# Expert choice of a routed layer made in three parts by token tile, with the work that the first gathers do not read put behind the indices

## The diff under test

The choice of experts (routed) is made in three parts: tile 0, tiles 1 and 2, tile 3. The first part stands in VectorE's order between the normalisation of tile 2 and the adds of tile 3. Places, at_slot and the lists (placed) are made in two parts: tiles 0 to 2, then tile 3; only the sums of places wait for the last tile's one-hot rows. TensorE makes the logits of tile 0 after g = 4 instead of after g = 5. ScalarE makes both copies of the last turned tile. Gathers are released by idx, and what they do not read (idy, the list places destu, the counts, the weights wsel) is computed behind it; the wait for idx is the last of GpSimd's waits. The fill of ones_b moves from GpSimd in the first block to VectorE at the start of the second. Some buffers change places in SBUF.

```diff
-                nc.gpsimd.memset(ones_b[:], 1.0).then_inc(r_fl, 1)
-                pool.wait_ge(e_o, MX_HEADS)
+                pool.wait_ge(e_mm, 2 * T)
                 for b in range(2):
                     nc.gpsimd.memset(xs[b][:], 0.0).then_inc(r_fl, 1)
-                pool.wait_ge(r_fl, 5)
+                pool.wait_ge(r_fl, 4)
                 pool.wait_ge(r_fw, 16)
-                pool.wait_ge(r_idx, 1)
                 pool.reg_mov(last_x, N - 1)
                 for b in range(2):
                     pool.wait_ge(s_xw[b], 16 * T // 2)
+                pool.wait_ge(r_idx, 1)
...
                 def logits(t):
                     if t == 0:
                         pe.wait_ge(r_c, 64)
-                    pe.wait_ge(r_ea, t + 1)
-                    pe.wait_ge(r_ed, t + 1)
+                    pe.wait_ge(r_ea, t + 1 + (t == T - 1))
+                    if t < T - 1:
+                        pe.wait_ge(r_ed, t + 1)
                     for k in range(KD):
-                        last = nc.tensor.matmul(pz[0][:, t * LOGITS:(t + 1) * LOGITS], h3T[t % 2][:, k, :], w_rt[:, k, :],
+                        last = nc.tensor.matmul(pz[0 < t < T - 1][:, t * LOGITS:(t + 1) * LOGITS], h3T[t % 2][:, k, :], w_rt[:, k, :],
                                                 start=(k == 0), stop=(k == KD - 1))
                     last.then_inc(r_lg, 1)
 
@@ -891,30 +892,32 @@
                     last.then_inc(e_mm, 1)
                     if g == 3:
                         rows_turned_3(0)
+                    if g == 4:
+                        logits(0)
                     if g == 5:
                         rows_turned_3(1)
-                        logits(0)
                 rows_turned_3(2)
                 logits(1)
                 logits(2)
                 rows_turned_3(3)
                 logits(3)
 
-                pe.wait_ge(r_hot, 1)
-                for t in range(T):
-                    o = pa[0][:, t * EXPERTS:(t + 1) * EXPERTS]
-                    for q in range(t):
-                        nc.tensor.matmul(o, before_ones[:, P:2 * P], hot2[:, q, :], start=(q == 0), stop=False)
-                    nc.tensor.matmul(o, before_ones[:, 0:P], hot2[:, t, :], start=(t == 0), stop=True)
-                for t in range(T):
-                    last = nc.tensor.matmul(pa[1][:, 0:EXPERTS], before_ones[:, P:2 * P], hot2[:, t, :],
-                                            start=(t == 0), stop=(t == T - 1))
+                for b, (lo, hi) in enumerate(PLACED):
+                    pe.wait_ge(r_hot, b + 2)
+                    for t in range(lo, hi):
+                        o = pa[3 * b][:, t * EXPERTS:(t + 1) * EXPERTS]
+                        for q in range(t):
+                            nc.tensor.matmul(o, before_ones[:, P:2 * P], hot2[:, q, :], start=(q == 0), stop=False)
+                        last = nc.tensor.matmul(o, before_ones[:, 0:P], hot2[:, t, :], start=(t == 0), stop=True)
+                    last.then_inc(r_pc, 1)
+                    for t in range(lo, hi):
+                        last = nc.tensor.matmul(pa[1][:, 0:EXPERTS], before_ones[:, P:2 * P], hot2[:, t, :],
+                                                start=(t == 0), stop=(t == T - 1))
                 last.then_inc(r_pc, 1)
-                for n in range(2 * T):
-                    ch, t = divmod(n, T)
-                    pe.wait_ge(r_at, n + 1)
-                    last = nc.tensor.matmul(pa[2][:, 0:EXPERTS], at_slot[:, n, :], hot_id[:, ch, t, :],
-                                            start=(n == 0), stop=(n == 2 * T - 1))
+                for i, (ch, t) in enumerate(SLOT_ORDER):
+                    pe.wait_ge(r_at, i + 1)
+                    last = nc.tensor.matmul(pa[2][:, 0:EXPERTS], at_slot[:, ch * T + t, :], hot_id[:, ch, t, :],
+                                            start=(i == 0), stop=(i == 2 * T - 1))
                 last.then_inc(r_it, 1)
...
                 h3_in(T - 1)
-                act.wait_ge(r_gm, 1)
+                act.wait_ge(r_tb, T)
+                nc.scalar.copy(h3T[(T - 1) % 2][:, 4:8, :], pa[5][:].rearrange("p (k n) -> p k n", k=4)).then_inc(r_ea, 1)
+                act.wait_ge(r_gm, len(ROUTED))
                 for t in range(T):
-                    nc.scalar.activation(junk_r[:, 0, t, 0:GROUPS], lg[:, t, 0:GROUPS], ACT.Exp,
+                    nc.scalar.activation(squared[:, t * GROUPS:(t + 1) * GROUPS], lg[:, t, 0:GROUPS], ACT.Exp,
                                          bias=sm[:, 0, t:t + 1], accum_out=sm[:, 1, t:t + 1]).then_inc(r_ex, 1)
-                act.wait_ge(r_gm, 2)
+                act.wait_ge(r_gm, len(ROUTED) + 1)
...
+                do.after(nc.vector.tensor_copy(before_ones[:], rc[:, 0:2 * P]))
+                dve.wait_ge(r_fl, 2)
+
+                def routed(b):
+                    lo, hi = ROUTED[b]
+                    n, s = hi - lo, slice(lo, hi)
+                    dve.wait_ge(r_lg, hi)
+                    do.after(nc.vector.tensor_tensor(
+                        lg[:, s, :], pz[b % 2][:, lo * LOGITS:hi * LOGITS].rearrange("p (t n) -> p t n", t=n),
+                        router_bias.unsqueeze(1).to_broadcast([P, n, LOGITS]), ALU.add))
+                    do.after(nc.vector.tensor_copy(gpad[:, s, 0:GROUPS], lg[:, s, 0:GROUPS]))
+                    for t in range(lo, hi):
+                        do.after(nc.vector.max(top_r[:, 0, t, :], gpad[:, t, :]))
+                        do.after(nc.vector.max_index(topi[:, 0, t, :], top_r[:, 0, t, :], gpad[:, t, :]))
+                    nc.vector.tensor_scalar(sm[:, 0, s], top_r[:, 0, s, 0], -1.0, None, ALU.mult).then_inc(r_gm, 1)
+                    do.after(nc.vector.tensor_copy(topf[:, 0, s, :], topi[:, 0, s, :]))
+                    do.after(nc.vector.tensor_tensor(
+                        oh[:, s, :], iota[:, 0:GROUPS].unsqueeze(1).to_broadcast([P, n, GROUPS]),
+                        topf[:, 0, s, 0:1].to_broadcast([P, n, GROUPS]), ALU.is_equal))
+                    prod = junk_r[:, 1, s, :].rearrange("p t (g e) -> p t g e", g=GROUPS)
+                    do.after(nc.vector.tensor_tensor(
+                        prod, lg[:, s, GROUPS:LOGITS].rearrange("p t (g e) -> p t g e", g=GROUPS),
+                        oh[:, s, :].unsqueeze(3).to_broadcast([P, n, GROUPS, PER_GROUP]), ALU.mult))
+                    do.after(nc.vector.tensor_reduce(sel[:, s, :], prod.rearrange("p t g e -> p t e g"), AX_X, ALU.add))
+                    for t in range(lo, hi):
+                        do.after(nc.vector.max(top_r[:, 1, t, :], sel[:, t, :]))
+                        do.after(nc.vector.max_index(topi[:, 1, t, :], top_r[:, 1, t, :], sel[:, t, :]))
+                    do.after(nc.vector.tensor_copy(topf[:, 1, s, :], topi[:, 1, s, :]))
+                    for ch in range(2):
+                        do.after(nc.vector.scalar_tensor_tensor(e_of[:, ch, s], topf[:, 0, s, 0], float(PER_GROUP),
+                                                                topf[:, 1, s, ch], ALU.mult, ALU.add))
+                    for ch in range(2):
+                        ins = nc.vector.tensor_tensor(hot[:, ch, s, :],
+                                                      iota.unsqueeze(1).to_broadcast([P, n, EXPERTS]),
+                                                      e_of[:, ch, s].unsqueeze(2).to_broadcast([P, n, EXPERTS]),
+                                                      ALU.is_equal)
+                        do.after(ins)
+                    nc.vector.tensor_tensor(hot2[:, s, :], hot[:, 0, s, :], hot[:, 1, s, :], ALU.add
+                                            ).then_inc(r_hot, 1)
+                    do.after(nc.vector.tensor_tensor(hot_id[:, :, s, :], hot[:, :, s, :],
+                                                     asg_no[:, :, s].unsqueeze(3).to_broadcast([P, 2, n, EXPERTS]),
+                                                     ALU.mult))
+
+                def placed(b):
+                    lo, hi = PLACED[b]
+                    s = slice(lo, hi)
+                    at = pa[3 * b][:, lo * EXPERTS:hi * EXPERTS].rearrange("p (t e) -> p t e", t=hi - lo)
+                    dve.wait_ge(r_pc, b + 1)
+                    for ch in range(2):
+                        do.after(nc.vector.tensor_tensor(junk_r[:, ch, s, :], hot[:, ch, s, :], at, ALU.mult))
+                        do.after(nc.vector.tensor_reduce(dest[:, ch, s], junk_r[:, ch, s, :], AX_X, ALU.add))
+                    for ch in range(2):
+                        for t in range(lo, hi):
+                            nc.vector.tensor_scalar(at_slot[:, ch * T + t, :], slot_no, dest[:, ch, t:t + 1], None,
+                                                    ALU.is_equal).then_inc(r_at, 1)
...
+                    if t == T - 2:
+                        routed(0)
+                routed(1)
+                routed(2)
+                for b in range(len(PLACED)):
+                    placed(b)
+                dve.wait_ge(r_it, 1)
```

(50 more changed lines are left out.)

## The program it belongs to

```python
def _hier_moe(h, w_group, b_group, w_router, b_router, w1, w3, w2):
    ...
    g_logits = (t @ w_group).astype(f32) + b_group.astype(f32)
    g_prob = jax.nn.softmax(g_logits, axis=-1)
    g_sel = jnp.argmax(g_logits, axis=-1)
    e_logits = ((t @ w_router).astype(f32) + b_router.astype(f32)).reshape(n_tok, N_GROUPS, EXP_PER_GROUP)
    e_prob = jax.nn.softmax(e_logits[rows, g_sel], axis=-1)
    top_p, top_i = lax.top_k(e_prob, TOP_K)
    top_p = top_p / jnp.sum(top_p, axis=-1, keepdims=True) * g_prob[rows, g_sel][:, None]
    expert = g_sel[:, None] * EXP_PER_GROUP + top_i
    ...
    xs = t_pad[slot_tok].reshape(n_blocks, MOE_BLOCK, d)
    def expert_block(args):
        xb, e = args
        hid = jax.nn.silu(xb @ w1[e]) * (xb @ w3[e])
        return hid @ w2[e]
    ...
```

## Where the time went without the edit

| | |
|---|---|
| median of 3 runs | 1359.05 us (1358.71 to 1360.3) |
| the profiled execution's own time | 1358.68 us |
| its span in the profile | 1356.9 us |
| PE busy | 1206.7 us (89%) |
| DVE busy | 532.0 us (39%) |
| ACT busy | 407.3 us (30%) |
| POOL busy | 95.1 us (7%) |
| DMA | 295.25 MB, mean 218 GB/s |

### Its profile

One profiled execution on the slowest core, in us unless ns is written; L12 is line 12 of the kernel. 1 busy time (PEld: TensorE's weight loads), 2 busy tenths in 40 slices (PEclk: granted clock), 3 DMA queues, 4 the chain that ended last, 5 costly groups with the idle time before them and its releaser, 6 DMA issues. The chain is left out here.

```text
span 1356.9 us, 15418 instructions
## 1 busy us (share of the span) xinstructions
PE 1206.7 (89%) x6082; PEld 803.1 (59%) x6082; DVE 532.0 (39%) x949; ACT 407.3 (30%) x673; POOL 95.1 (7%) x127
## 2 busy tenths in 40 slices
PE   6999999999999999999999793999977997877781
PEld 5887877686778788888887583333333333333330
DVE  5324454567768348745355644111010010000014
ACT  6234443344543442243243321112111111111112
POOL 2000000000000000000000001211111111111100
PEclk9999999999999999999999995999999999999996
DMA  7222212212022222343413654899999999999995
GB/s 272 95 92 81 96 67 99 94 63 75 34 74 90 93 74 99 107 155 101 164 65 122 278 217 163 300 416 406 410 420 389 411 402 413 419 416 417 413 399 201
DMA packets 49436, 295.25 MB, mean 218 GB/s; under 512 B 8711, under 2 KB 8983, under 8 KB 20053
## 3 DMA queue, kind: packets, MB, share of 16 engines
q1 hardware_dynamic: 40340, 273.48, 51.6%
q0 software_dynamic: 8448, 18.69, 4.1%
q10 hardware_dynamic: 576, 2.10, 0.4%
HBM read 290.21 MB, written 12.93 MB: 223 GB/s over the span
## 5 line engine op out<-in xcount | busy, mean ns | idle before, releaser
L1799 PE MATMUL e_u<-w_raw,xT 128*64 128x512 f32 x1056 | 242.9, 606 | 54.3 <-DMA w_raw<-in_w 51.2
L1799 PEld LDWEIGHTS e_u<-w_raw,xT 128*64 128x64 f32 x1056 | 81.0, 139 | 211.5 <-issue 207.8
L2118 DVE SCALAR_TENSOR_TENSOR tn<-tn,e_u 64x512 f32<-64x512 f32 x33 | 22.4, 680 | 423.8 <-ACT tn L2027 423.8
L291 DVE TENSOR_TENSOR s_lo<-s_raw,s_hi 128x2048 fp32r<-128x2048 f32 (+1 forms) x68 | 138.6, 2038 | 55.4 <-ACT s_hi L286 54.8
L286 ACT CAST s_hi<-s_raw 128x2048 fp32r<-128x2048 f32 (+1 forms) x68 | 115.9, 1704 | 110.2 <-PE pz L594 41.1
L1809 PE MATMUL e_y<-w_raw,hidT 128*64 128x512 f32 x528 | 122.3, 606 | 15.4 <-ACT hidT L2022 15.4
L562 PE MATMUL pz<-hT_hi,s_hi 128*128 128x512 f32 x288 | 116.4, 404 | 0.0
L562 PE MATMUL pz<-hT_hi,s_lo 128*128 128x512 f32 x288 | 113.0, 393 | 0.0
L562 PE MATMUL pz<-hT_lo,s_hi 128*128 128x512 f32 x288 | 113.0, 392 | 0.0
L2017 ACT COPY xT<-e_x 128x512 f32<-128x512 f32 x33 | 19.3, 586 | 311.5 <-PE e_x L1784 311.5
L578 PE MATMUL pz<-hT_hi,s_hi 128*128 128x512 f32 x256 | 102.2, 399 | 0.5
(11 more groups left out here) (368 smaller groups left out, 1869.9 us busy)
## 6 DMA issues: line engine op xcount, KB each, us to landing
w_raw<-in_w SPq DMA_DIRECT2D x192, 1024.0 KB, 27.6
s_raw<-in_w_mix SPq DMA_DIRECT2D x30, 1024.0 KB, 4.9
s_raw<-in_w_gb SPq DMA_DIRECT2D x32, 768.0 KB, 4.3
s_raw<-in_w_out_pieces SPq DMA_DIRECT2D x4, 1024.0 KB, 4.8
w_raw<-ys_scratch SPq DMA_DIRECT2D x8, 512.0 KB, 7.0
x_sb<-in_x SPq DMA_DIRECT2D x4, 512.0 KB, 4.9
rel_bias<-in_rel_tiles POOLq DMA_DIRECT2D x8, 256.0 KB, 3.0
decay<-in_decay POOLq DMA_DIRECT2D x8, 256.0 KB, 4.2
```

The lines of the kernel that those rows point to most:

```text
L291: nc.vector.tensor_tensor(w_lo[n % 2][:, 0:w], w_raw[n % 2][:, 0:w], w_hi[n % 2][:, 0:w].bitcast(F32), ALU.subtract).then_inc(w_split, 1)
L1799: m = nc.tensor.matmul(ps_u[o][lo:lo + FIRST, :], xT[b][:, k * FIRST:(k + 1) * FIRST], raw[j][:, kk * FF:(kk + 1) * FF], start=k == 0, sto ...
L2118: nc.vector.scalar_tensor_tensor(tn[:], tn[:], 1.0, ps_u[b][0:FIRST, :], ALU.add, ALU.mult).then_inc(s_hm, 1)
```

## Expected

The second block's weight stream sets the end and starts only after the first block, whose end is the serial routing chain. 6.7 - 3.4 - 0.3 = 3.0 us, with some tenths 3.3 us: 1355.7 us, between 1353.2 and 1358.0.

## On the chip

The edit hardly moved the run time (-0.37%).

The change made the kernel faster: median 1352.78 us (1350.35 to 1354.92, 20 runs) against 1358.02 us for the kernel before in the same comparison, ratio 0.9963 with a 95% interval of 0.9954 to 0.9972. That is 5.0 us (3.8 to 6.2) gained where 3.3 were forecast. The kernel before also measured 1.0 us less in this comparison than in the three runs that the forecast started from (1359.05), so the predicted 1355.7 us lies 2.9 us too high, and its lower bound of 1353.2 us misses the median by 0.4.

What follows compares the result with a forecast made beforehand.

Steps and rivals of the forecast that it cites:

- the second block's stream of weights carries a shift of the first block's end to the end of the kernel: Second block: gapless weight transfers set the end, so time the routing gives back comes out almost whole.
- the chain behind the last logits gets 6.7 us shorter: End of first block: choice 3.7 us instead of 7.2, hot2 to indices 5.4 instead of 8.6, together 6.7 us removed.
- some tenths with the release by idx: Start of the gathers: released by idx with the other waits already past, some tenths of a us gained.
- work behind idx is hidden by the gathers: End of first block: the 2.3 us of work behind idx hides beside GpSimd's gathers.
- 0.3 us of memset stand ahead of the job table: Start of second block: the memset of ones_b on VectorE puts 0.3 us ahead of the job table.
- the choice of tile 0 makes the last logits 3.4 us late: First block: tile 0's choice (3.7 us) ahead of tile 3's adds makes the last logits end 3.4 us later.
- 2 us of later adds: VectorE, tile 3: the add that ended at 809.5 us ends near 811.5, 2 us later.
- 1.4 us for the logits of tile 2: TensorE: the logits of tile 2 take 3.6 us, tile 3's pace, instead of 2.23, 1.4 us more.
- The prediction's way to a slower time: First block: last logits 6.5 us later, tail behind idx 2 us more, giving 1361.5 us; chance of slower 0.09.

## Looking back

### Why the prediction had the direction right and the gain too small

The main cause of the measured gain is that the serial chain behind the last logits became 7.3 us shorter. From the first instruction of the last choice to the start of the second block it is 24.49 us in the kernel before and 17.19, 17.22 and 17.24 us in three profiles that have the changed kernel's instructions up to there. Of that, 5.1 us go again when the choice of experts is made in one part for all tiles (22.31 us), and 1.6 us go again when only the places are made in one part (18.81 us). The two overlap, since the places of three tiles can be counted early only where their choice is made early. The other 2.2 us stay gone with the choice in one part. Most of them, 2.0 us, lie between the one-hot rows and the release of the gathers (6.68 us instead of 8.65), where places are still made in two parts and read without a copy, and the gathers don't wait for idy; no run took these apart. The parts of it in one profile: last logits to one-hot rows 3.55 us instead of 7.23, and one-hot rows to the release of the gathers 5.23 instead of 8.65.

Point by point:

- That the second block's stream of weights carries a shift of the first block's end to the end of the kernel: right in size for this change, where everything moves together. The blocks met 4.4 to 6.3 us earlier, by one profile of the kernel before and two of the changed one, and 5.0 us (3.8 to 6.2) came out. As a rule for the job table alone it is too strong: a delay that put the first refill 9.2 us later, and nothing else, cost about 6.0 us (4.0 to 8.0 by that kernel's own interval).
- That the chain behind the last logits gets 6.7 us shorter, and some tenths with the release by idx: right, 7.3 us.
- That work behind idx is hidden by the gathers: right. It ended at 831.95 us, the second gather's issue at 833.04.
- That 0.3 us of memset stand ahead of the job table: measured 0.31. VectorE's further steps to the table took 0.4 us more as well, 6.46 instead of 6.04 us, because two of them ran at 0.52 and 0.44 instead of 0.29 and 0.24 us. This was not foreseen: behind the memset both start 0.57 us after the start of one of GpSimd's indirect issues, where before they started at most 0.2 us after one.
- That the choice of tile 0 makes the last logits 3.4 us late. **This is the step that failed**, a term of the sum that was too large: it held 2 us of later adds and 1.4 us for the logits of tile 2 at the pace of tile 3's (3.6 us). The adds ended 1.66 us later, and the pace is not fixed. With the same instructions up to there, the last choice started 12.61 us after the turn of tile 2 (TensorE's transposes of that tile) in one profile and 14.50 us in three others; in the kernel before it was 11.65. Counted from the one profile of the kernel before, the price is 1.0 us where TensorE's granted clock is still 1.00 at the logits of tile 2 (they take 1.98 us), and 2.9 us where it is already 0.50 (3.63 us). In the second kind the 1.4 us for the logits was right, and the rest is the adds and 0.26 us less wait for the last copy of a turned tile, which ScalarE now makes. The 11.65 us isn't fixed either: in a kernel whose TensorE order from that turn on is that of before (the choice in one part), and whose clock fell 0.8 us sooner, it was 12.04 us. Like compared with like, the price may so be nearer to 2.5 us in the second kind.

The sum with measured terms is 7.3 - 2.9 - 0.3 = 4.1 us in executions of the one kind and 7.3 - 1.0 - 0.3 = 6.0 us in those of the other, or 3.7 and 5.6 us with the 0.4 us that VectorE's slower steps took. The measured 5.0 us lies between. Of the 2.9 us by which the forecast time of 1355.7 us was too high, 1.0 us is not the change at all: the forecast started from 1359.05 us for the kernel before, which measured 1358.02 us beside the changed one. The prediction's way to a slower time (last logits 6.5 us later and 2 us more of tail) adds up with its own terms to 1361.2 us and not 1361.5; a delay of 6.5 us and a tail of 2 us more were seen in no profile.

The times themselves fall into two groups: of the 20 executions of the changed kernel 7 took 1350.35 to 1351.29 us and 13 took 1352.48 to 1354.92, with none between; of ten in a second comparison 3 took 1350.18 to 1350.54 us and 7 took 1351.80 to 1354.06. The profiled execution with the late fall of the clock took 1350.76 us, and the one with the early fall 1352.83 us. That the two groups are these two kinds would fit the 1.9 us between the kinds in part, as the medians of the first two groups lie 2.8 us apart; only those two profiles of the changed kernel bear on it.

The Trainium skill, in "TensorE: Matmul & The Clock Gate" under "Part 1: The HAM clock gate (the "warmup" mystery)", says that the chip judges TensorE's activity on a schedule of its own, which doesn't start anew with the kernel, so that the point of a transition differs from run to run. The traces agree that it differs: counted from the same turn of tile 2, the clock fell after about 3.9, 3.9, 4.6 and 6.9 us in four profiles with the same instructions before it. They differ in size: the Trainium skill gives 500 ns to either side for the rise at the first matmuls, and these falls lie 3.0 us apart.

What the early choice costs is in part paid back, in one kind of execution nearly whole. With nothing ahead of tile 3 the last logits were there at 816.7 us, but VectorE was still choosing for tiles 0 to 2 until 819.3, and the second block started only 1.2 us earlier than in the changed kernel's first profile, but 3.1 us earlier than in the second, in which the clock fell early. So the cost of standing ahead of tile 3 is not shown to be small in executions of that kind. The kernel with nothing ahead of tile 3 took 0.9951 (0.9937 to 0.9965) of the kernel before, against 0.9963 for the change; the intervals overlap, so that it is better isn't shown.

What stays open is why the clock falls just there. With TensorE's two gaps filled by matmuls that nothing reads it stayed at 1.00 through the last logits in the one profile taken. But in two kernels with a gap of only 0.26 us before the logits of tile 2 it fell after 3.8 us in one, with TensorE at work, and after 10.1 in the other, when it had run out of work. Whether filling helps in every execution wasn't established.

### What to carry to other kernels

A serial chain of small steps over all tiles is worth splitting so that only the last tile's part stands behind the last input; here 7.3 us of the chain went, while the instructions that do it became more. Work put ahead of the last tile is priced by what the next engine does with the delay, so look at both ends: the adds were 1.7 us later, the last choice 1.0 or 2.9. Where one profile shows a matmul group partly at the lower clock, don't carry either pace into the sum as certain, but give both, and let the range hold both.

### What the runs showed of the hardware

- The fall of TensorE's granted clock from 1.00 to 0.50 came between 3.8 and 10.1 us after the same event in seven profiles, and after 13.6 us in the one with filled gaps. In five of the eight TensorE stood idle when it came (for 0.9 to 1.8 us by then), in three it was at work. It moved the chain by 1.9 us between executions of the same instructions.
- Two small steps of VectorE (TENSOR_SCALAR of 128x257 and 128x32 elements) took 0.51 to 0.52 and 0.43 to 0.44 us in the six profiles in which they started 0.57 or 0.58 us after the start of one of GpSimd's indirect issues, and 0.29 and 0.24 us in the two in which they started at most 0.2 us after one or with none on its way. GpSimd's third and fourth issue took 1.08 and 1.02 to 1.03 us in those six, and 0.96 us in the two. That the two engines hold each other up there is argued from this.
- 26 memsets of 128x257 elements on VectorE, each waiting for the one before, took 0.27 us each and started 0.39 to 0.40 us apart, the same ahead of GpSimd's first indirect issue as beside all later ones.
- One stretch of 4 us beside GpSimd's gathers moved 296 GB/s at a DMA share of 1.03, and the three stretches after it 408 to 426 GB/s at 1.00 and 1.01.
